# Byte offsets and row pitch of TensorE's operands in a four-layer diffusion step

### Which function is being tuned?

```python
def half_ffn(x, shift, scale, gate, g, w_gu, w_down):
    h = modulate(x, g, shift, scale)
    a, u = jnp.split(h @ w_gu, 2, axis=-1)         # (384, 1024) @ (1024, 2 * 2816)
    return x + FFN_RES * gate * ((jax.nn.silu(a) * u) @ w_down)   # (384, 2816) @ (2816, 1024)
...
        xp = half_ffn(xp, ...); xs = half_ffn(xs, ...)
        # mixer: q, k, v = h @ w_qkv ; attention ; xp = xp + mp[5] * (o @ w_o)
        xp = half_ffn(xp, ...); xs = half_ffn(xs, ...)
```

### Which lines change?

The rows of `h_hi` and `h_lo` get a pitch of 448 elements (1792 bytes) in place of 386 (1544 bytes); the views used are as wide as before. Unused spaces of 96, 32, 64, 64 and 64 bytes per partition are put between the operands' buffers, and of 32 and 192 bytes ahead of `act_hi` and `act_lo`. To make room, `rstd` and `msq` become parts of one tile, three of the value tiles of kind C lie in parts of `w_raw`, and `qt` of the kinds A, B and D lies in `rbc`. No instruction is added, taken away or moved.

```diff
--- before.py
+++ after.py
@@ -1,4 +1,5 @@
 from contextlib import ExitStack
+from itertools import count
 
 import numpy as np
 
@@ -19,6 +20,7 @@
 N_TOK = N_CTX + N_LAT
 TT = N_TOK // P
 N_MOVE = N_TOK + 2
+N_ROW = 448
 N_PAST = 128
 D_FF = 2816
 KF = D_FF // P
@@ -242,10 +244,16 @@
 
 
 def build(nc, a, out):
+    spaces = count()
     with ExitStack() as ctx:
         def sb(name, shape, dt=F32):
             return ctx.enter_context(nc.sbuf_tensor(name, shape, dt))[:]
 
+        def space(n):
+
+
+            ctx.enter_context(nc.sbuf_tensor(f"space{next(spaces)}", [P, n // 4], F32))
+
         def sem(name):
             return ctx.enter_context(nc.semaphore(name))
 
@@ -253,12 +261,19 @@
 
 
         x = sb("x", [P, KD, N_TOK])
-        h_hi = sb("h_hi", [P, KD, N_MOVE], F32R)
-        h_lo = sb("h_lo", [P, KD, N_MOVE], F32R)
+        h_hi = sb("h_hi", [P, KD, N_ROW], F32R)[:, :, 0:N_MOVE]
+        space(96)
+        h_lo = sb("h_lo", [P, KD, N_ROW], F32R)[:, :, 0:N_MOVE]
+        space(32)
 
         w_raw = [sb(f"w_raw{i}", [P, SLOT]) for i in range(2)]
-        w_hi = [sb(f"w_hi{i}", [P, SLOT], F32R) for i in range(2)]
-        w_lo = [sb(f"w_lo{i}", [P, SLOT], F32R) for i in range(2)]
+        w_hi = [sb("w_hi0", [P, SLOT], F32R)]
+        space(64)
+        w_hi.append(sb("w_hi1", [P, SLOT], F32R))
+        space(64)
+        w_lo = [sb("w_lo0", [P, SLOT], F32R)]
+        space(64)
+        w_lo.append(sb("w_lo1", [P, SLOT], F32R))
 
         ident = sb("ident", [P, P])
         ones = sb("ones", [P, P])
@@ -270,8 +285,8 @@
         ssq = sb("ssq", [P, N_TOK])
         sq = [sb(f"sq{i}", [P, N_MOVE]) for i in range(2)]
         rbc = sb("rbc", [P, N_MOVE])
-        rstd = sb("rstd", [P, 4])
-        msq = sb("msq", [P, 4])
+        stats_of = sb("stats_of", [P, 8])
+        rstd, msq = stats_of[:, 0:4], stats_of[:, 4:8]
         cond_t = sb("cond_t", [P, KD, 32])
         tmp = [sb(f"tmp{i}", [P, N_MOVE]) for i in range(2)]
 
@@ -414,7 +429,9 @@
                     with ExitStack() as at_first:
                         v["boot"] = [at_first.enter_context(nc.sbuf_tensor(f"boot{i}", [P, BOOT_COLS], F32))[:]
                                      for i in range(KD)]
+                    part("space_hi", [P, 8])
                     v["act_hi"] = part("act_hi", [P, KF * N_TOK], F32R)
+                    part("space_lo", [P, 48])
                     v["act_lo"] = part("act_lo", [P, KF * N_TOK], F32R)
                     v["slab"] = [part(f"slab{i}", [P, D]) for i in range(SLAB_SLOTS)]
                     v["junk"] = [part(f"junk{i}", [P, D]) for i in range(2)]
@@ -430,7 +447,9 @@
                     v["qraw"] = [part(f"qraw{i}", [P, TT, 2, C_QK]) for i in range(2)]
                     v["kraw"] = [part(f"kraw{i}", [P, 4, 2, C_NOPE]) for i in range(2)]
                     v["qn"] = part("qn", [P, 4, 4, C_QK])
-                    v["v"] = [part(f"v{i}", [P, 4, 2 * HD]) for i in range(4)]
+                    v["v"] = [w_raw[i][:, at:at + 8 * HD].rearrange("p (t d) -> p t d", t=4)
+                              for i, at in ((0, WO_CHUNK), (0, WO_CHUNK + 8 * HD), (1, SLOT - 8 * HD))]
+                    v["v"].append(part("v3", [P, 4, 2 * HD]))
                     v["cdn"] = part("cdn", [P, TT, C_DOWN])
                     cdn = v["cdn"].rearrange("p t c -> p (t c)")
                     v["sqq"] = cdn[:, 0:6 * C_QK].rearrange("p (t h c) -> p t h c", t=TT, h=2)
@@ -466,7 +485,7 @@
                     v["nrm"] = part("nrm", [P, TT, nh * HD])
                     v["qn"] = part("qn", [P, TT, (HPG[kind] + 2) * HD])
                     v["g"] = part("g", [P, nh * HD])
-                    v["qt"] = part("qt", [P, 1, N_TOK])
+                    v["qt"] = rbc[:, 0:N_TOK].unsqueeze(1)
                     v["kt"] = part("kt", [P, 1, N_TOK])
                     v["ck"] = part("ck", [P, KV_HEADS if kind in "AB" else HEADS // 2, N_PAST])
                     v["cv"] = part("cv", [P, (KV_HEADS if kind in "AB" else HEADS) * HD])
```

### What did one profiled run look like?

The page is one execution under the profiler, slowest core; times in us unless marked ns, Lnnn a source line. Parts: engine busy times, 40 slices in busy tenths (PEclk is TensorE's granted clock), DMA queues, the critical chain, the costliest instruction groups (busy, mean ns, idle before and its releaser), DMA issues.

```text
span 3017.6 us, 44338 instructions
## 1 busy us (share of the span) xinstructions
PE 2948.7 (98%) x17575; PEld 2854.4 (95%) x17575; DVE 2274.4 (75%) x3506; ACT 1247.4 (41%) x2001; POOL 127.8 (4%) x135
## 2 busy tenths in 40 slices
PE   8999989999999998999999999999999999999999
PEld 6999879999999988999999987799999999889999
DVE  6889787788787777878787767677878877767553
ACT  3332464433333355443333247644333323554432
POOL 0000110000000010000000011000000001320000
PEclk9999999999999999999999999999999999999999
DMA  7556304455455512555445521155554454324332
GB/s 288 196 212 230 114 32 173 183 195 207 167 188 196 197 66 71 188 188 205 187 181 188 213 98 52 57 195 188 193 188 183 187 217 174 105 60 180 125 136 94
DMA packets 87722, 490.21 MB, mean 162 GB/s; under 512 B 11825, under 2 KB 13169, under 8 KB 51377
## 3 DMA queue, kind: packets, MB, share of 16 engines
q1 hardware_dynamic: 83696, 480.42, 43.1%
q0 software_dynamic: 3904, 8.24, 1.0%
HBM read 485.33 MB, written 3.29 MB: 162 GB/s over the span
## 4 chain that ended last, share of the span: by engine, by line
PE 54%; issue 38%; DVE 4%; ACT 3%; DMA 1%; POOL 0%; SPq 0%; DVEq 0%; ACTq 0%; POOLq 0%
PE ps L734 16%; PE ps L753 8%; PE ps L739 8%; PE ps L773 6%; PE ps L928 4%; PE ps L757 4%; PE ps L719 1%; PE ps L872 1%; DMA boot<-in_mod_w 1%; PE ps L907 1%; PE ps L857 1%; PE ps L850 1%; PE ps L945 0%; DVE C_stat L1754 0%; ACT w_hi L1111 0%
## 5 line engine op out<-in xcount | busy, mean ns | idle before, releaser
L734 PE MATMUL ps<-h_hi,w_hi 128*128 128x386 f32 x2688 | 911.5, 339 | 0.0
L734 PE MATMUL ps<-h_lo,w_hi 128*128 128x386 f32 x2688 | 909.0, 338 | 0.0
L1426 DVE TENSOR_TENSOR w_lo<-w_raw,w_hi 128x2048 fp32r<-128x2048 f32 (+3 forms) x282 | 706.2, 2504 | 40.1 <-ACT w_hi L1111 39.8
L1446 DVE CUSTOM_DVE_ANT_0 F_junk<-F_slab,cond,mod_b 128x1024 f32<-128x1024 f32 x544 | 693.3, 1298 | 0.0
L1111 ACT ACTIVATE w_hi<-w_raw 128x2048 fp32r<-128x2048 f32 (+4 forms) x278 | 579.0, 2083 | 15.2 <-DMA w_raw<-in_ffn_dn 9.9
L734 PEld LDWEIGHTS ps<-h_hi,w_hi 128*128 128x128 f32 x2688 | 507.6, 189 | 0.0
L739 PE MATMUL ps<-h_hi,w_lo 128*128 128x386 f32 x2688 | 505.6, 340 | 0.0
L734 PEld LDWEIGHTS ps<-h_lo,w_hi 128*128 128x128 f32 x2688 | 505.5, 188 | 0.0
L739 PEld LDWEIGHTS ps<-h_hi,w_lo 128*128 128x128 f32 x2688 | 479.4, 189 | 0.0
L753 PE MATMUL ps<-F_act_lo,w_hi 128*128 128x384 f32 x1408 | 478.7, 340 | 0.0
L753 PE MATMUL ps<-F_act_hi,w_hi 128*128 128x384 f32 x1408 | 474.9, 337 | 0.0
(11 more groups left out here) (354 smaller groups left out, 3326.2 us busy)
## 6 DMA issues: line engine op xcount, KB each, us to landing
w_raw<-in_ffn_gu SPq DMA_DIRECT2D x176, 1024.0 KB, 4.7
F_slab<-in_mod_w SPq DMA_DIRECT2D x272, 512.0 KB, 5.6
w_raw<-in_ffn_dn SPq DMA_DIRECT2D x64, 1408.0 KB, 6.4
w_raw<-in_d_w SPq DMA_DIRECT2D x8, 1536.0 KB, 7.0
boot<-in_mod_w SPq DMA_DIRECT2D x8, 1024.0 KB, 10.2
w_raw<-in_a_w SPq DMA_DIRECT2D x4, 1536.0 KB, 6.6
w_raw<-in_b_w SPq DMA_DIRECT2D x4, 1536.0 KB, 6.7
w_raw<-in_c_w SPq DMA_DIRECT2D x8, 544.0 KB, 3.7
```

The costliest lines, as they stand in the source:

```text
L734: pe.matmul(ps[:, 2 * par + u, 0:N_MOVE], w[0][:, k, u, :], h[:, k, :], start=(k == 0 and h is h_hi), stop=False)
L1426: dve.tensor_tensor(w_lo[par][:, 0:w], w_raw[par][:, 0:w], w_hi[par][:, 0:w], ALU.subtract).then_inc(w_split_lo.sem, 1)
L1446: dve.tensor_tensor_reduce(out=junk[c][:], in0=w, in1=cond[:, c, :], scale=scale, scalar=mod_b[:, n:n + 1], op0=ALU.mult, op1=ALU.add, acc ...
```

### What were the times without the change?

| | before |
|---|---|
| time, median of 3 | 3018.96 us (3018.91 to 3019.79) |
| profiled execution: time / span | 3019.43 us / 3017.6 us |
| TensorE matmul busy | 2948.7 us (98%), 17575 matmuls |
| TensorE weight load busy | 2854.4 us (95%) |
| VectorE busy | 2274.4 us (75%) |
| ScalarE busy | 1247.4 us (41%) |
| granted TensorE clock, mean | 0.997 |
| DMA | 490.21 MB, mean 162 GB/s |
| chain that ended last | PE 54%, issue 38%, DVE 4%, ACT 3%, DMA 1% |

### What was predicted before the run?

The prediction took TensorE to bound the kernel nearly everywhere; about 12,670 FFN matmuls, each 2.9 ns closer to the next, would save 37 us from 3019 us, giving 2982 us, range 2920 to 3022.

### Did it help?

Run time stayed within half a per cent, down by 0.41%.

| | before | after |
|---|---|---|
| time, median of 6 runs | 3018.93 us (3018.03 to 3021.3) | 3006.93 us (3006.4 to 3008.85) |
| ratio, 95% interval | | 0.9959 (0.9948 to 0.9969) |
| span of the profiled execution | 3017.6 us | 3007.0 us |
| up product (`gu_step`), 8064 matmuls | 1429.1 us | 1422.4 us |
| down product (`dn_step`), 4224 matmuls | 746.1 us | 738.7 us |

The kernel is 12 us (0.4%) faster. The last three rows are sums of start-to-start intervals over all 17575 matmuls of each trace: the two FFN products give 14.1 us, and 3.3 us are lost elsewhere (projections +1.1, transposes of q and k +1.2, output product and scores +0.9 and +0.8, small parts either way). They come to 10.8 us and not to 12, since the profiled execution of after was the slowest of its six (3008.85 us).

A forecast was written before the change was run, and what follows sets the result against it.

The forecast's parts named there:

- That TensorE alone sets the time, at the full granted clock, and that only the interval counts: FFN stretches: TensorE busy for the whole 50 us in both windows, so neither VectorE nor DMA sets the end.
- That the interval depends on where the two operands lie: Matmuls of the FFN: the interval was taken to depend a little on where the two streams lie, 176.8 against 173.8 ns.
- The sign that the step was read from: Projection, same columns and bytes as the down product: 16 intervals at 173.8 ns against 176.8, with operands' places and roles different.
- That the row pitch matters little: FFN windows, counted against the gain: rows of 1544 and 1536 bytes gave 284 and 285 matmuls, so pitch seemed to matter little.
- that the two extra columns explain the 284 against 285 matmuls: Up against down product windows: 386 columns in place of 384 were said to explain the one matmul fewer.
- That different offsets bring the FFN loops to the better of the two intervals, 12,670 x 2.9 ns = 37 us: Both FFN loops and some 380 first-chunk matmuls: a guess that new offsets save 2.9 ns each, 37 us, all on the path.
- That up and down product gain the same per matmul: Both FFN loops, 3 x 2688 and 3 x 1408 matmuls: one saving of 2.9 ns was applied to every matmul.
- That the shared buffers bring no wait: Values of C with the raw weights, turned queries with the broadcast row: no new wait in the code, nothing put in.

### Why the prediction had the side right and the size wrong

The main cause: the change moved TensorE's operands against each other in SBUF, and this shortened the interval between matmuls of the FFN, by 1.7 ns in the down product (746.1 to 738.7 us over 4224 matmuls) and by 0.8 ns in the up product (1429.1 to 1422.4 us over 8064). That is 14.1 us. All the rest took 3.3 us more in the two traces, so that their spans differ by 10.6 us (3017.6 and 3007.0); the medians of six runs differ by 12.0 us. In the windows read of both products TensorE was busy throughout, before and after, so no wait was involved, and the instructions are the same. In what follows, the difference of two operands is the place of the stationary weights less the place of the moving activations, in bytes modulo 256; the low pass is the third of the down product's matmuls that reads `w_lo` with `act_hi`, and the high pass reads `w_hi` with `act_hi` and `act_lo` in turn.

- **That TensorE alone sets the time, at the full granted clock, and that only the interval counts: right.** In 50 us of the down product of the kernel before there are 285 matmuls, whether VectorE is busy for 49.33 us of them (at 240 us) or for 19.02 us (at 2950 us). The Trainium skill, "SBUF — State Buffer", section "SBUF: two separate sides", says that TensorE has ports of its own and that only the pair shared by VectorE and GpSimd causes contention among engines; the equal counts agree with it.
- **That the interval depends on where the two operands lie: right, and now shown.** With the activation buffers alone moved, the down product fell from 746.1 to 741.4 us while the up product, which does not touch them, stayed at 1429.1 us. With every buffer moved by 96 bytes together, both stayed as they were (1429.1 and 746.1 us), every interval to 2 ns. So the buffers' places against each other count, not their places against boundaries of 64 to 256 bytes. The sign that the step was read from is weaker: that the matmuls of the projection (in the attention stages, with the weights moving) stood closer together was seen in 16 intervals, and whether its exchanged roles or its places made them so was not taken apart. That the step came out right was in part luck.
- **That the row pitch matters little: right.** With the new pitch alone and the buffers' first rows where they were, the up product gained 1.7 us, and the kernel's time did not show it (ratio 0.9997, interval 0.9987 to 1.0006). The step's reason, that the two extra columns explain the 284 against 285 matmuls, was too simple: two columns can cost far more than that, as the step on the up product shows below.
- **That different offsets bring the FFN loops to the better of the two intervals, 12,670 x 2.9 ns = 37 us: this step failed.** The gain was 1.1 ns a matmul on average (14.1 us over 12,288): at 2.9 ns the down product was to gain 12.2 us and gained 7.4, the up product 23.4 and gained 6.7. The target itself was read low: it came from 16 intervals of one projection at 173.8 ns, while the matmuls of this form have 175.0 ns over the whole trace (1129 intervals, gaps above 190 ns left out). And different offsets are not good offsets. In the down product only one of the two low weight buffers got the fast interval (173.5 ns in the low pass, at difference 96), the other, still at difference 160, stayed at 176.7 ns, and the high pass went from 176.6 to 174.9 ns. Nor is it different places for high and low parts that help: with both activation buffers of the kernel before moved by the same 192 bytes, and nothing else, the down product took 732.0 us, 6.7 us less than in the changed kernel, and the whole kernel 3007.59 us in one run.
- **That up and down product gain the same per matmul: wrong.** With all operands at one difference (96 bytes) the down product was at its best, 173.3 ns, and the up product at its worst, 180.0 ns, and the kernel took 3031.19 us. The reason there is the columns: with 384 in place of 386 in the up product of that kernel, which leaves out nearly all of the term of the modulation's shift, its matmuls took 173.3 ns too and the kernel 2977.4 us. Two columns cost 6.7 ns a matmul there, eight times the 0.8 ns of two periods at 2.4 GHz. What they cost at other places was not measured; no placing tried brought the up product below 1422 us with 386 columns.
- **That the shared buffers bring no wait: nothing speaks against it.** With the pitch alone, in which all the sharing is there, all but the FFN products took 834.5 us (834.3 before). The 3.3 us more of the changed kernel thus do not come with the sharing. How much of them comes with the moved places is not shown: with both activation buffers moved by 192 bytes, which nothing outside the FFN reads, the rest took 836.3 us, so one trace can differ from another by 2 us without any cause in these stages' own operands.

The parts do not add up, either. In the down product, moving the weights alone and moving the activations alone gave 4.7 us each, and the whole change 7.4; in the up product, the pitch alone gave 1.7 us, the weights alone cost 2.0, and the whole change, which also moves `h_lo`, gained 6.7. One ground for it is shown: an interval also hangs on the matmuls before. From a kernel with all differences at 224, moving `act_lo` alone by 64 bytes took the low pass, which never reads it, from 173.3 to 176.6 ns. And from the kernel before with `act_hi` and `act_lo` at 32 and 224, putting `act_lo` at 32 too took the low pass, with its own two places the same, from 176.6 to 173.2 ns.

What stays open is the rule. In the down product a difference of 96 or 32 gave 173.3 to 173.5 ns wherever it stood alone in a pass (32 and 96 in turn gave 174.8), 160 alone always gave 176.6 to 176.7 ns, and 224 gave either. It gave 176.6 ns even in a pass in which both activations stood at that difference: the high pass of every second chunk with the weights alone moved. What in the memory or in the engine makes it so no run here tells, nor whether 256 is the right modulus. Which of the moves together made the up product's 6.7 us was not taken apart.

### What carries over to other kernels?

Where TensorE is busy without a wait and its matmuls still take some per cent more than columns over clock, take the start-to-start interval by buffer and by pass from the trace: a regular pattern of several nanoseconds that differs between buffers of equal work is a matter of placement, worth up to 2% of such a stretch here. Move buffers against each other and measure, since effects do not add and different places are not good in themselves. A first try is one common place for the operands that alternate in a loop, at several distances from the other side: in the down product all operands at one difference gave 173.3 ns with 96 and with 224, but 176.6 ns with 160, where the kernel before had them. And count the columns before the bytes: without the two columns beyond 384 the up product took 1397.9 us, and with them 1422.4 us at the best placing tried. They do a part of the work, though, which would have to be done elsewhere.

### What did the runs show of the hardware that was not expected?

- Matmuls of the same shape, at the same granted clock and with no wait, had intervals of 170 to 183 ns in the up product before, the same at each place of a chunk to 1 ns from chunk to chunk, but for the first of these chunks in each stage. Where all settled to one value, it was 173.3 ns (384 columns) or 180.0 ns (386 columns); 173.3 ns was also the mean where intervals of 171 and 176 ns took turns. At the clock's 2.4 GHz level these are 416 and 432 periods, 16 apart, and 176.7 ns, the mean of several mixed patterns, is 424; that intervals come in such steps is a reading of these numbers, not shown by itself.
- The Trainium skill, "TensorE: Matmul & The Clock Gate", section "Back-to-back issue gap", gives columns over 2.4 GHz plus about 2.5 ns for a matmul by itself at the warm clock; for 384 columns that is an estimate of 162.5 ns. The best here was 173.3 ns, with a new weight load between any two fp32r matmuls. The same page of the Trainium skill, section "Wait — 56ns, not 53.3ns?", calls the excess a fixed cost per matmul; here it was 13.3 to 16.6 ns for 384 columns, by place and history, and the measurement decides.
- The low pass, which reads one operand pair, kept its 173.3 or 176.6 ns over all of its 22 matmuls, whichever of the two the matmuls before it had led to. In the kernel with the pitch alone changed, the down product's pattern (174, 180, 175, 178 ns) stood one matmul earlier in the first FFN stage than in the others, with the same sum over a chunk to 4 ns of 11,660.
